# Transposing q and k by DMA in the place of TensorE in a hybrid attention layer

**Trace summary.** The page is one execution under the profiler, slowest core; times in us unless marked ns, Lnnn a source line. Parts: engine busy times, 40 slices in busy tenths (PEclk is TensorE's granted clock), DMA queues, the critical chain, the costliest instruction groups (busy, mean ns, idle before and its releaser), DMA issues.

```text
span 2062.0 us, 33763 instructions; the slowest of 8 cores (2024.4 to 2062.0 us)
## 1 busy us (share of the span) xinstructions
PE 1890.5 (92%) x11462; PEld 983.1 (48%) x11638; DVE 877.0 (43%) x1529; ACT 572.1 (28%) x880; POOL 557.3 (27%) x1176
## 2 busy tenths in 40 slices
PE   5899999998999888889897699999999999989997
PEld 1344444445555545556554254445444544434443
DVE  1344455564565436566666311111111111119877
ACT  0233332222444425456665211111111111100000
POOL 3454555554444422223222011111111111100000
PEclk9788999999999999999999799999999999999999
DMA  9758699979886566676646557876876774596732
GB/s 155 122 102 141 115 157 168 156 141 168 178 167 124 108 126 156 164 149 155 166 102 165 167 121 153 154 165 139 156 151 143 144 152 100 95 233 227 255 113 82
DMA packets 74166, 305.90 MB, mean 148 GB/s; under 512 B 21776, under 2 KB 33296, under 8 KB 62992
## 3 DMA queue, kind: packets, MB, share of 16 engines
q0 software_dynamic: 30384, 124.57, 39.2%
q10 hardware_dynamic: 3584, 89.27, 17.2%
q1 hardware_dynamic: 40032, 89.89, 13.6%
HBM read 383.83 MB, written 131.60 MB: 250 GB/s over the span
## 4 chain that ended last, share of the span: by engine, by line
PE 73%; DMA 11%; DVE 5%; issue 5%; ACT 5%; POOL 2%; DVEq 0%; ACTq 0%; SPq 0%; POOLq 0%
PE p_acc L571 21%; PE p_gb L707 11%; PE p_ga L702 11%; PE p_o L742 10%; PE p_ma L718 6%; DMA cbk<-ck_b 5%; PE p_acc L593 4%; PE p_mb L723 3%; PE p_nd L648 3%; DMA xT<-xt 2%; PE p_tr L619 1%; DMA m_s<-mo 1%; ACT biasKV L770 1%; PE p_st L633 1%; DMA hs<-xo 1%
## 5 line engine op out<-in xcount | busy, mean ns | idle before, releaser
L571 PE MATMUL p_acc<-w,xT 128*128 128x512 bf16 (+1 forms) x2712 | 650.1, 385 | 38.5 <-DMA w<-w_b2kv 16.0
L571 PEld LDWEIGHTS p_acc<-w,xT 128*128 128x128 bf16 x2800 | 266.5, 101 | 311.4 <-issue 125.6
L1100 DVE TENSOR_TENSOR tA<-p_ma,sa 128x512 f32<-128x512 f32 (+1 forms) x80 | 48.9, 612 | 539.8 <-PE p_ma L718 517.2
L742 PE MATMUL p_o<-wo,mT 128*128 128x512 bf16 x1066 | 235.9, 381 | 11.2 <-DVE hs L1112 9.3
L707 PE MATMUL p_gb<-xg,wch 128*128 128x512 bf16 (+1 forms) x1264 | 244.7, 347 | 0.0
L702 PE MATMUL p_ga<-xg,wch 128*128 128x512 bf16 (+1 forms) x1264 | 244.7, 347 | 0.0
L831 ACT ACTIVATE PT<-p_st 128x1024 bf16<-128x1024 f32 x165 | 167.8, 1017 | 182.5 <-PE p_st L633 127.0
L593 PE MATMUL p_acc<-xT,w 128*128 128x256 bf16 x1536 | 188.7, 279 | 0.0
L1240 POOL TENSOR_TENSOR mo<-tA,tB 128x512 bf16<-128x512 f32 x64 | 68.0, 1062 | 407.5 <-DVE tB L1103 407.5
L955 DVE TENSOR_TENSOR PT<-PT,maskt 128x1024 bf16<-128x1024 bf16 x165 | 123.4, 749 | 127.6 <-ACT PT L831 126.1
L742 PEld LDWEIGHTS p_o<-wo,mT 128*128 128x128 bf16 x1088 | 106.7, 98 | 140.2 <-issue 13.5
(11 more groups left out here) (134 smaller groups left out, 2006.7 us busy)
## 6 DMA issues: line engine op xcount, KB each, us to landing
sst_b<-cache_b ACTq DMA_DIRECT2D x64, 1020.0 KB, 8.1
xT<-xt POOLq DMA_DIRECT2D x73, 512.0 KB, 9.5
wch<-wch POOLq DMA_DIRECT2D x16, 1408.0 KB, 27.5
hs<-xo SPq DMA_DIRECT2D x17, 1024.0 KB, 9.4
cbk<-ck_b POOLq DMA_DIRECT2D x16, 1024.0 KB, 15.4
y<-hs SPq DMA_DIRECT2D x16, 1024.0 KB, 5.0
sst_b<-cache_b ACTq DMA_DIRECT2D x16, 1008.0 KB, 10.9
xs<-xT SPq DMA_DIRECT2D x17, 512.0 KB, 10.5
```

Source lines behind the costliest of these rows:

```text
L571: mm = e.matmul(p_acc[st["bank"]][:, 0:st["w"]], lhsT=xT[n % 4][:, k, :], rhs=wslot[st["slot"]][:, k, 0:st["w"]], start=(k == 0), stop=(k ...
L742: mm = e.matmul(po[b][:], lhsT=mT[n % 2][:, k, tl * 128:(tl + 1) * 128], rhs=wo[cg][:, k, :], start=(k == 0), stop=(k == 15))
```

**Starting point.**

| what | value |
|---|---|
| time, median of 3 runs (lowest to highest) | 2048.74 us (2045.66 to 2063.91) |
| time of the profiled execution | 2063.55 us, its span 2062.0 us |
| TensorE busy | 92% of the span |
| VectorE, ScalarE, GpSimd busy | 43%, 28%, 27% |
| DMA engines: q0 (GpSimd), q10, q1, share of 16 engines | 39.2%, 17.2%, 13.6% |
| projection and attention stage | to about 1150 us of the span |

**Computes.**

```python
qa, ka, va, za, qb, kb, vb, zb, ga, gb = _in_proj(x, w_in, b_in)      # x @ w_in + b_in
qa, ka = _rope(qa, pos), _rope(ka, pos)
oa, _ = _banded_attention(qa, ka, va, A_WINDOW - 1, sink_a)
for (win, dil), q, k, v in zip(B_PAIRS, qb, kb, vb):                  # (128,1) (512,4) (2048,16)
    q, k = _rope(q, pos), _rope(k, pos)
    o, lse = _banded_attention(_fold(q, dil), _fold(k, dil), _fold(v, dil), win // dil, None)
    ...
ob = _combine_dilations(outs, lses)
ya, yb = oa * jax.nn.silu(za), ob * jax.nn.silu(zb)
m = jax.nn.sigmoid(ga) * (ya @ w_br_a) + jax.nn.sigmoid(gb) * (yb @ w_br_b)
y = LayerNorm(DN_ALPHA * x + m @ w_out)
```

**Patch.** Step T moves from TensorE to SyncE's DMA queue: a transposing DMA reads `qkb` and writes `kT` or `qT` in SBUF. The PSUM tile `p_tr`, the identity in the masks (and its load) and both copies are gone. Step T of a tile stands at its last projection piece plus two in SyncE's order; the places of QK and PV in the plan stay as they were. For the B groups `qkb` has two halves of 768 columns, used in turn; A uses the first 1152 columns. Two semaphores `tT` count the transposes, of even and odd tiles. The diff, without the lines of the identity and of counters that are no longer needed:

```diff
@@ -147,7 +147,7 @@
         t["two_before"] = tiles[t["n"] - 2] if t["n"] >= 2 else None
 
 
-    cur, last_full, kv_user = 0, [], {}
+    cur, last_full, kv_user, tt = 0, [], {}, [0, 0]
     for t in tiles:
         g = t["g"]
         second = t["z"] and t["kind"] == "main" and t["zi"]
@@ -162,10 +162,11 @@
         put(t["p"][-1]["i"], 5, op="R", t=t)
         t["tr"] = []
         for j0 in [None] + (list(range(0, g["nqc"], 4)) if t["full"] else []):
-            st = put(i, 4, op="T", t=t, j0=j0, use=count["tr"])
-            count["tr"] += 1
+            st = put(t["p"][-1]["i"] + 2, 8.5, op="T", t=t, j0=j0)
             t["tr"].append(st)
             i += gap
+        tt[t["n"] % 2] += len(t["tr"])
+        t["tT"] = tt[t["n"] % 2]
         if not t["full"]:
             continue
         if t["kind"] == "samp":
@@ -399,7 +399,7 @@
         kvf = [sb(f"kvf{i}", [128, 512], F32, nxt()) for i in range(3)]
         rt = [sb(f"rt{i}", [128, 18, 2, 8], F32, nxt()) for i in range(2)]
         R7 = nxt()
-        qkb = sb("qkb", [128, 1152], BF16, nxt())
+        qkb = sb("qkb", [128, 1536], BF16, nxt())
         kT = sb("kT", [128, NKV, 2, 128], BF16, nxt())
         vt = sb("vt", [128, NKV, 2, 3, 64], BF16, nxt())
         PT = [sb(f"PT{i}", [128, 1024], BF16, nxt()) for i in range(2)]
@@ -453,7 +453,7 @@
         w_in = [sems(f"w_in{i}_", 4) for i in range(6)]
         x_in, xa_in, xs_done = sems("x_in", 4), sems("xa_in", 4), sems("xs_done", 4)
         acc_full, acc_free = sems("acc_full", 2), sems("acc_free", 2)
-        tr_full, tr_free = sem("tr_full"), sem("tr_free")
+        tT = sems("tT", 2)
         roped, packed, bd_done = sem("roped"), sem("packed"), sem("bd_done")
         st_full, exped, masked, pv_done = sem("st_full"), sem("exped"), sem("masked"), sem("pv_done")
         fin_act, fin_dve, fin_step, y_done = sem("fin_act"), sem("fin_dve"), sem("fin_step"), sem("y_done")
@@ -605,21 +604,9 @@
                         mm = e.matmul(pg[0][which][:], lhsT=wch[0][:, 16 * which + k, :], rhs=xg[0][:, :, k, :], start=(k == 0), stop=(k == 15))
                     if half:
                         mm.then_inc(g_full[which][0], 1)
-                elif op == "T":
-                    if st["use"] == 0:
-                        e.wait_ge(mask_in, 16)
-                    if st["j0"] is None:
-                        e.wait_ge(packed, n + 1)
-                        src = [g["nq"] + 128 * c for c in range(g["nch"])]
-                    else:
-                        src = [128 * (st["j0"] + j) for j in range(4)]
-                    if st["use"]:
-                        e.wait_ge(tr_free, st["use"])
-                    for j, c in enumerate(src):
-                        mm = e.matmul(p_tr[:, j * 128:(j + 1) * 128], lhsT=qkb[:, c:c + 128], rhs=ident, start=True, stop=True)
-                    mm.then_inc(tr_full, 1)
                 elif op == "QK":
-                    e.wait_ge(tr_free, t["tr"][1 + st["hf"]]["use"] + 1)
+                    e.wait_ge(tT[n % 2], 16 * t["tT"])
+                    e.wait_ge(tT[st["kt"]["n"] % 2], 16 * st["kt"]["tT"])
                     if st["u"]:
                         e.wait_ge(exped, st["u"])
                     kk, q = kT[:, st["kt"]["kv"]], qT[:, st["hf"], t["fi"] % 2]
@@ -690,7 +677,6 @@
                     if c == 0 and n:
                         e.wait_ge(xg_in[n], 16 * tiles_of[n][1])
                     if it == 0:
-                        e.wait_ge(tr_free, plan["count"]["tr"])
                         e.wait_ge(c_fin, 64)
                     if it == 1:
                         e.wait_ge(fin_dve, units[-1]["fd"])
@@ -801,19 +787,8 @@
                     e.wait_ge(acc_full[st["bank"]], st["use"] + 1)
                     c2 = st["c2"]
                     sigmoid(e, st, g, [(c2 + j, slice(256 * j, 256 * j + 256)) for j in range(2)])
-                elif op == "T" and st["j0"] is not None:
-                    e.wait_ge(tr_full, st["use"] + 1)
-                    old = t["full_two_before"]
-                    if st["j0"] and t is samp_tile["A"]:
-                        e.wait_ge(y_done, G["B0"]["tiles"][-1]["y_last"])
-                    if old:
-                        e.wait_ge(st_full, old["units"][-1]["last_u"] + 1)
-                        if old["kind"] == "samp":
-                            e.wait_ge(bd_done, bd_tiles.index(old) + 1)
-                    e.activation(out=qT[:, st["j0"] // 4, t["fi"] % 2], in_=p_tr[:].rearrange("p (a b) -> p a b", a=4),
-                                 func=AF.Copy).then_inc(tr_free, 1)
                 elif op == "BD":
-                    e.wait_ge(tr_free, t["tr"][-1]["use"] + 1)
+                    e.wait_ge(tT[n % 2], 16 * t["tT"])
                     if g["isA"]:
                         e.wait_ge(cp_done, 2 * NSAMP)
                     else:
@@ -940,16 +915,10 @@
                             i0, i1 = (v[:, cols].rearrange("p (a b) -> p a b", a=2) for v in (bank, sig))
                         op_ = e.scalar_tensor_tensor(out=o, in0=i0, scalar=bfm[:, b:b + 1], in1=i1, op0=ALU.add, op1=ALU.mult)
                     op_.then_inc(acc_free[st["bank"]], 1)
-                elif op == "T" and st["j0"] is None:
-                    e.wait_ge(tr_full, st["use"] + 1)
-                    if t["kv_before"] is not None:
-                        e.wait_ge(st_full, t["kv_before"] + 1)
-                    e.tensor_copy(out=kT[:, t["kv"], 0:g["nch"], :],
-                                  in_=p_tr[:, 0:128 * g["nch"]].rearrange("p (a b) -> p a b", a=g["nch"])).then_inc(tr_free, 1)
                 elif op == "QK":
                     e.wait_ge(exped, st["u"] + 1)
                     if st["u"] == 0:
-                        e.wait_ge(mask_in, 32)
+                        e.wait_ge(mask_in, 16)
                     pt = PT[st["u"] % 2][:].rearrange("p (a b) -> p a b", a=8)
                     m = maskt[:, st["moff"]:st["moff"] + 128].unsqueeze(1).to_broadcast([128, 8, 128])
                     e.tensor_tensor(out=pt, in0=pt, in1=m, op=ALU.mult).then_inc(masked, 1)
@@ -1183,8 +1152,11 @@
                         e.wait_ge(cs_in, 16)
                     if n >= NCS and n % CSP == 0 and n < NXT:
                         e.wait_ge(cs_in, 16 * (2 + (n - NCS) // CSP))
-                    if n:
-                        e.wait_ge(tr_full, tr_last[n - 1] + 1)
+                    if n >= 2:
+                        e.wait_ge(tT[n % 2], 16 * tiles[n - 2]["tT"])
+                    if n and g["isA"]:
+                        e.wait_ge(tT[(n - 1) % 2], 16 * tiles[n - 1]["tT"])
+                    o = 0 if g["isA"] else 768 * (n % 2)
                     e.wait_ge(acc_free[t["p"][0]["bank"]], t["p"][0]["use"] + 1)
                     rope(e, t, kv[:, 0:nk], 0, nhk)
                     if t["full"]:
@@ -1192,10 +1164,10 @@
                             e.wait_ge(acc_free[p_["bank"]], p_["use"] + 1)
                         rope(e, t, qf[:, 0:nq], nhk, nh)
                         e.wait_ge(roped, t["roped"])
-                        e.tensor_copy(out=qkb[:, 0:nq], in_=qf[:, 0:nq])
+                        e.tensor_copy(out=qkb[:, o:o + nq], in_=qf[:, 0:nq])
                     else:
                         e.wait_ge(roped, t["roped"])
-                    e.tensor_copy(out=qkb[:, nq:nq + nk], in_=kv[:, 0:nk])
+                    e.tensor_copy(out=qkb[:, o + nq:o + nq + nk], in_=kv[:, 0:nk])
                     if t["kv_before"] is not None:
                         e.wait_ge(pv_done, t["kv_before"] + 1)
                     e.tensor_copy(out=vt[:, t["kv"], 0:g["nch"], 0:3:2, :],
@@ -1244,13 +1216,11 @@
             for qt in range(4):
                 w_part(e, "b2kv", 0, qt)
             x_part(e, tiles[1])
-            e.dma_start(out=ident, in_=masks_d[:, M_ID:M_ID + 128]).then_inc(mask_in, 16)
             for t in tiles[2:4]:
                 x_part(e, t)
             for qt in range(4):
                 w_part(e, "b2q", 1, qt)
-            e.wait_ge(mask_in, 16)
-            e.dma_start(out=maskt[:, 0:M_ID], in_=masks_d[:, 0:M_ID]).then_inc(mask_in, 16)
+            e.dma_start(out=maskt[:], in_=masks_d).then_inc(mask_in, 16)
             e.memset(qbd[:], 0.0).then_inc(qbd_zero, 1)
             pool_attention(e)
             e.wait_ge(packed, len(tiles))
@@ -1313,6 +1283,24 @@
                     sl_ = slice(st["n"] % NCS, st["n"] % NCS + CSP)
                     e.wait_ge(cs_in, 16 * (1 + (st["n"] - NCS) // CSP))
                     e.dma_start(out=cs_sb[:, sl_], in_=cs_d[:, st["n"]:st["n"] + CSP]).then_inc(cs_in, 16)
+                elif op == "T":
+                    o = 0 if g["isA"] else 768 * (n % 2)
+                    if st["j0"] is None:
+                        e.wait_ge(packed, n + 1)
+                        if t["kv_before"] is not None:
+                            e.wait_ge(st_full, t["kv_before"] + 1)
+                        o += g["nq"]
```

(24 more changed lines are left out.)

**Predicted.** The prediction took TensorE, with its in-order queue, to set the pace in the projection and attention stage. Its sum was 2049 - 49 (transposes and idle time removed) + 100 (waits for the round trip) = 2100 us, range 2005 to 2260 us.

**Outcome.** Slower: a run takes 10.2% more time than it did.

The changed kernel takes 2267.16 us (median of 4 runs, 2250.18 to 2289.11) against 2049.16 us before (4 runs): 1.102 times as long, with a 95% interval of 1.093 to 1.111. The forecast was 2100 us.

The account below looks back on a forecast made before the run.

Parts of the forecast that it names:

- The direction and the place: Projection and attention stage: score matmuls wait on a DMA round trip; slower by over 1%, chance 0.57.
- the size of that wait: Score matmuls of B2 and B1: 9 us for the transpose pair, 3 us wait per 34 full tiles, about 100 us.
- The slack that I had read: B tile, packed rows complete to score matmul: 6.8 us, about 6.1 once the transposes no longer fill some of it.
- the gate pieces (z) in B0 and A hide the round trip: Groups B0 and A: z pieces lie between and hide the round trip, so no wait was counted there.
- the 49: TensorE: removing 502 transpose matmuls (28 us) and the idle time before them (21 us) wins 49 us at most.
- My strongest way to the other side: Score matmuls: the pair lands within 6 us, none waits, 40 of the 49 us are won: 2009 us.

**Why the prediction was right about the direction and wrong about the size.**

**The direction and the place were right.** The forecast was a slower kernel, because the score matmuls would wait on a DMA round trip in the place of a short way through TensorE. They do: their wait for the transposed q is 220 us as a mean of the cores (257 on the slowest), against nothing before.

**The failed step is the size of that wait.** I put 9 us on the pair of transposes, k's and q's of one tile, a wait of 3 us for each of the 34 full tiles of the groups B2 and B1, 100 us in all. I took it from a plain 256 KB store of the same queue that landed in 6.3 us. In these groups, from the issue of k to the landing of q, the pair took 12.4 us as a mean of all cores and 30.9 at most. On the slowest core the q transpose alone has a median landing of 9.9 us, and its issue starts 1.3 us behind that of k; 26 tiles waited, 7.5 us each, 194 us in all. The slack that I had read, some 6 us between the end of packing and the scores, was right (5.9 us as a median of these waits). I scaled by bytes and by one median, and said that the transposes share rings with the loads; in the trace the x and cache loads go on another queue (q0) than the transposes (q1), and what they share is the 16 DMA engines. What counts there is packets and backlog: a 128x512 bf16 transpose is 512 packets of 256 bytes, and while GpSimd's queue was busy over 80%, only 56 such packets began per us, against about 200 with it near idle. And a median hides the tail: landings reach 27 us, and TensorE, in order, pays for each.

**That the gate pieces (z) in B0 and A hide the round trip held for A alone.** In B0 six tiles waited, for 62 us on the slowest core. In A the wait was 1 us.

**The gain was mis-sized as well.** I counted 28 us of transpose matmuls and 21 us of idle time before them as won at most. With the transposing DMAs replaced by copies of 512 bytes, so that the round trip was bare, the kernel took 2057.9 us, 0.5% over before: the bare round trip beside the loads still cost 44 us of wait and took back nearly all of the 49. That leaves 5 us won where 10 were lost; the other 15 are not accounted for one by one. My strongest way to the other side, that the pair lands within 6 us and 40 us are won, was thus out of reach in this plan: even these tiny pairs took 7.1 us as a median in B2 and B1.

**The main cause of the 218 us** is that the transposes land late because they share the DMA engines with GpSimd's loads, on a path where TensorE waits in order. With those loads mostly cut, the changed kernel took 2063 us and the mean wait was 70 us, while the kernel before with the same cut took 2021 us: the change's cost fell from 218 to 42 us. The cost can be laid out in steps, each a run with all loads in place: copies of 512 bytes in the place of the transposes, 2058 us; plain copies of all bytes in whole rows, 2141; the same bytes in runs of 256 bytes, 2207; transposed, 2267. So 83 us come with the bytes, some 66 with the number of packets, and about 60 with transposing itself, 43 of which I estimate from its longer issue (2.6 against 1.2 us a tile). The 2207 is a single execution, so the last two are rough.

**A second cost is the clock,** which the forecast left out. After a wait of 19.67 us for q, eight matmuls took 3.60 us, against 1.89 at full rate. Timeline after (start, us; idle before):

```profile
433.43 0.61 PE L620 MATMUL p_st<-qT,kT 64*128 64x256 bf16 x4 [19.67 <-DMA qT<-qkb]
433.98 3.60 PE L570 MATMUL p_acc<-w,xT 128*128 128x512 bf16 x8
```

That is 1.2 against 2.4 GHz. Over 300 to 550 us the granted clock was 0.85, against 0.97 before. On core 3, the same 2512 projection matmuls were busy 606.9 us before and 631.8 us after, 25 us more. Core 3, first before, then after:

```profile
L571 PE MATMUL p_acc<-w,xT 128*128 128x512 bf16 x2512 | 606.9, 387 | 29.5 <-DMA w<-w_b2kv 16.0 <-DMA xT<-xt 7.9 <-DVE zTA L941 5.4
```

```profile
L570 PE MATMUL p_acc<-w,xT 128*128 128x512 bf16 x2512 | 631.8, 402 | 32.9 <-DMA w<-w_b2kv 15.8 <-DVE zTA L916 6.8 <-DMA w<-w_b2q 5.6
```

Against it stands a gain that the forecast left out as well. TensorE's waits for cache loads (`cbk`), 19 us before as a mean of the cores, are under 1 us after.

**What stays open.** With the scores placed three pieces later in B2 and B1, which gave the round trip about 5 us more, the kernel took 2197 us, 3% less than the changed one but 7.6% over before. I had expected 2110 to 2170. The pairs took 13.4 us in the place of 12.4 as the stalls shrank; that denser loads are the reason fits the trace but was not isolated. A longer delay was not tried; by my reading of the plan, GpSimd's wait for a free v buffer would then close a circle with TensorE's order.

**What to carry to other kernels.**

A transfer that moves onto a DMA queue is to be priced by its packets beside the loads that run at the same moment, and by its slow landings, not by the bytes or the median of a plain store. Take the time between the producer's end and the consumer's start from the timeline, and set it against issue and landing of the smallest transfers of that queue in the same stage (here 7.1 us for a pair of 512-byte copies against 6.1 us of slack): where that alone doesn't fit, the waits eat the gain before any data is moved. Transposes of 0.055 us each on an engine that is busy anyway were cheap; what replaces them has to be off its in-order path.

**What the runs showed of the hardware that I had not expected.**

- A plain copy of 16 rows of 32 bytes had a median landing of 5.9 us beside the loads, and 1.6 us at best.
- The issue of a transposing DMA holds SyncE's queue for 1.18 us (128x256) and 1.46 us (128x512), medians; plain copies of the same tiles in 256-byte runs took 0.59 and 0.60 us.
- The 256-byte packets of SyncE's queue took 30 ns as a mean with transposing and 20.5 ns in the plain copies in 256-byte runs; beside a full queue of GpSimd's about 1.5 of them began for each packet of 2 KB or more.
